# A router that reads the raw residual, with the norm's weights in its rows and the gathers in other places

## The chip, the cores and the metric

The kernel runs on one core of a Trainium2 chip. The metric is the time of one execution of the whole program on the device, in microseconds (us). The program before took 1477.9 us, the median of 3 runs (1473.82 to 1481.07).

## What is computed

One inference step of a two-layer decoder on 512 prompt tokens and 32 sample tokens (8 sequences of 4), all in float32, with a model width of 1024. Layer 0 mixes tokens with a gated linear recurrence, layer 1 with differential attention over a paged cache of 2048 keys per sequence. Each layer ends in the same way, and that end is what the change touches:

```python
h = h + mix                                              # mix = o @ w_o
h = h + hier_moe(rmsnorm(h, norm_ffn_w[l]), ...)

def rmsnorm(x, w, eps=NORM_EPS):
    y = xf * lax.rsqrt(jnp.mean(xf * xf, axis=-1, keepdims=True) + eps)
    return y * w

def hier_moe(h, w_group, w_sub, w_gate, w_up, w_down):
    pg = softmax(hf @ w_group)                           # 4 groups
    gidx, gprob = argmax(pg), max(pg)
    sub_all = einsum('btd,gde->btge', hf, w_sub)         # 4 experts in each group
    sub = sub_all of the chosen group
    vals, idx = lax.top_k(sub, 2)                        # two experts for a token
    w2 = softmax(vals) * gprob
    ...                                                  # 16 experts, gate, up, silu, down
```

A token's logit is the sum over features d of h[d] * r * w[d] * router[d, n], where r is the token's inverse root of the mean square and w the norm's weight. The argmax and the top two pick the experts; the experts themselves work on the normed token.

## The kernel before, in words

Tokens lie in five tiles: four of 128 prompt tokens (t = 0 to 3) and one of the 32 sample tokens (t = PT = 4). `MixOut` is the end of a layer's mixing: it projects the mixed tokens, adds them to the residual `h`, norms the sum, computes the router's 20 logits and picks the experts. It takes the tiles in the order ORDER = (0, 1, PT, 2, 3); i counts places in that order, so the sample tile is i = 2 and the last is i = 4. `Experts` follows, with 16 experts one after the other. Both classes run once per layer: in the trace the first layer's `MixOut` is at about 375 to 486 us (its normed tokens lie in the tile `hgrn_v`), the second's at about 1162 to 1273 us (`moe_xs`).

Every engine has its own instruction list, written out by hand, and runs it in order. Semaphores join them: `projected`, `added`, `n_xs`, `n_turned`, `n_out_v`, `n_out_a`, `logit`, `picked`, `placed`, `selected` and so on count tiles that have passed a step. For a tile the steps are these. TensorE (PE) turns the gated tile (`turn`), projects it in two halves of 512 columns (`project`, L1440, L1443 for the sample tile). VectorE (DVE) adds each half to `h` (`add`, L1365). ScalarE (ACT) squares and sums `h` (`squares`) and takes the root (`root`). DVE makes the inverse root (`inverse_root`, L324 to L328) and writes the normed tile `xs` (`norm`, L1379), with the features in another order, so that chunk c holds every eighth feature. PE turns `xs` (`norm_turn`, L1452), DVE and ACT copy the halves out of the banks (`norm_out`, L1387 and L1312), and PE multiplies by the router's rows (`logits`, L1463). DVE picks the two experts in 16 small operations (`pick`, L1121 to L1136), PE counts the places by a triangular matrix (`place`, L1474 and L1477), and DVE turns the counts into slots (`slots`, L1144 to L1152). With the slots known, GpSimd scatters the tile's rows of `xs` to memory for the experts 1 to 15, and PE gathers the rows of expert 0 at once by a matmul with a selection matrix (`gather`, L1227), so that `Experts` can begin with its first `gate_up` (L1739) as soon as the last tile's gather is copied out.

The steps of neighbouring tiles are interleaved by hand in the bodies of `vector`, `scalar` and `tensor`. On PE the pass of tile i is: first half of the projection, turn of tile i + 1, place of i - 2, norm_turn of i - 1, half of the second projection, logits of i - 1, the rest of the second projection. On DVE it is: norm of i - 1, add, turned_out of i + 1, slots of i - 2, norm_out and pick of i - 1, add. What is left for the last tile stands behind the loop.

The SyncE queue (SP) loads the norm's weights, the router and three experts' weights at the beginning of the stage (`load_ahead`); the gate and up weights of experts 3 and 4 follow when the last projection is done, their down weights, which lie on `xT`, when the last logits are done.

## Time and profile before

| | before |
|---|---|
| median of 3 runs | 1477.9 us (1473.82 to 1481.07) |
| the profiled execution | 1483.33 us, span 1481.5 us |
| PE busy | 1305.9 us, 88% |
| DVE busy | 726.8 us, 49% |
| ACT busy | 410.8 us, 28% |
| mean granted clock of PE | 0.934 |
| HBM traffic | 302.61 MB read, 43.52 MB written |

The profile lists one execution. The span is the time from its first to its last instruction; some 1.8 us of the execution lie around it. A busy share is the share of the span in which an engine works. A row of the timeline gives a start, a duration, the engine, the line, the operation with its output and inputs, and in square brackets how long the engine had been idle and who released it; a float32 matmul or its weight load may appear as more than one record, so "x16" stands for 8 matmuls with their loads or parts. The granted clock is 1.00 at 2.4 GHz and 0.50 at 1.2 GHz.

### The profile page before, as it was taken

To read this page: it belongs to the slowest core of one execution; us is meant where nothing else is said; L and a number is where in the kernel's file an instruction comes from. 1 tells how busy PE (TensorE), PEld (TensorE's weight loads), DVE (VectorE), ACT (ScalarE), POOL (GpSimd) and SP (SyncE) were. 2 spreads that over 40 slices of the span, in tenths; PEclk is the share of its full clock that TensorE was granted. 3 is DMA by queue.
4 is the path that set the end of the run, shared out by engine and by line. 5 is a ranking of instruction groups with operands and counts; after the bars stand their busy time and mean duration, and the time that the engine had idled before them with its cause. 6 is when DMAs were issued, how large, how long until landed. Compare 5 with 4: busy or idle time off the path is not lost. (4 is left out here: it accounts for less than half of the span.)

```text
span 1481.5 us, 29946 instructions
## 1 busy us (share of the span) xinstructions
PE 1305.9 (88%) x11855; PEld 769.3 (52%) x11855; DVE 726.8 (49%) x1881; ACT 410.8 (28%) x1098; POOL 176.3 (12%) x247
## 2 busy tenths in 40 slices
PE   6999999998799998966999989858778699998897
PEld 3445555565366654534555545435554355755542
DVE  3445777676565311137353544368875565321123
ACT  3024445353210211133213121234546211121112
POOL 2002233222010000013021100100100001000002
PEclk9999999999898899987999999988998799799998
DMA  6150435223714899994455989899999622899925
GB/s 231 58 149 14 134 112 169 73 77 132 285 54 170 306 363 346 320 326 163 150 201 223 341 316 351 320 410 405 406 385 346 235 96 89 335 371 343 327 73 192
DMA packets 133278, 348.15 MB, mean 235 GB/s; under 512 B 22491, under 2 KB 52366, under 8 KB 124942
## 3 DMA queue, kind: packets, MB, share of 16 engines
q1 hardware_dynamic: 115906, 313.63, 59.3%
q0 software_dynamic: 4992, 17.83, 3.3%
q10 hardware_dynamic: 12236, 14.72, 3.0%
q8 instruction: 97, 1.59, 0.5%
q14 instruction: 47, 0.39, 0.1%
HBM read 302.61 MB, written 43.52 MB: 234 GB/s over the span
## 5 line engine op out<-in xcount | busy, mean ns | idle before, releaser
L409 PE MATMUL bank<-wring,xT 128*128 128x512 f32 x448 | 200.0, 601 | 0.0
L409 PEld LDWEIGHTS bank<-wring,xT 128*128 128x128 f32 x448 | 84.1, 192 | 100.2 <-issue 100.1
L1440 PE MATMUL bank<-wring,xT 128*128 128x512 f32 x256 | 120.1, 623 | 2.0 <-DVE xT L1360 2.0
L883 PE MATMUL bank<-xT,wring 128*128 128x512 f32 x256 | 113.5, 601 | 3.9 <-DVE hgrn_g L707 3.9
L2798 DVE STREAM_TRANSPOSE attn_k_pages<-attn_k_pages 128x1024 f32<-128x1024 f32 x64 | 77.6, 1232 | 46.5 <-DMA attn_k_pages<-cache_k 45.8
L883 PEld LDWEIGHTS bank<-xT,wring 128*128 128x128 f32 x256 | 48.7, 193 | 65.1 <-issue 59.6
L1440 PEld LDWEIGHTS bank<-wring,xT 128*128 128x128 f32 x256 | 49.6, 200 | 59.9 <-issue 59.8
L2798 DVE STREAM_TRANSPOSE wring<-wring 128x1024 f32<-128x1024 f32 x44 | 52.7, 1224 | 46.2 <-DMA wring<-cache_k 46.1
L785 DVE COPY_PREDICATED gla_att<-level_masks,bank 128x512 f32<-128x512 int32 x48 | 35.1, 731 | 71.8 <-PE bank L903 71.8
L2315 PE MATMUL bank<-xT,wring 128*128 128x512 f32 x128 | 56.9, 597 | 0.0
L903 PE MATMUL bank<-gla_qe,gla_ke 128*128 128x128 f32 x384 | 49.7, 285 | 0.0
L1662 DVE TENSOR_TENSOR hgrn_g<-hgrn_g,bank 128x128 f32<-128x128 f32 x32 | 7.8, 284 | 83.7 <-ACT hgrn_g L1613 83.7
L1662 DVE TENSOR_TENSOR attn_qo<-attn_qo,bank 128x128 f32<-128x128 f32 x32 | 7.8, 284 | 83.0 <-ACT attn_qo L1613 83.0
L903 PEld LDWEIGHTS bank<-gla_qe,gla_ke 128*128 128x128 f32 x384 | 46.2, 196 | 3.1 <-DVE gla_att L785 2.7
L569 ACT ACTIVATE gla_diff<-gla_diff 128x512 f32<-128x512 f32 (+1 forms) x48 | 30.6, 638 | 57.5 <-DVE gla_diff L750 48.4
L1620 ACT ACTIVATE moe_norm_w<-bank 128x512 f32<-128x512 f32 x32 | 19.1, 597 | 84.7 <-PE bank L1768 84.7
L2921 ACT ACTIVATE attn_shared<-attn_shared,pa_stat 128x128 f32<-128x128 f32 (+2 forms) x64 | 35.2, 556 | 14.5 <-DVE pa_stat L2781 14.5
L2675 PE MATMUL bank<-attn_k_pages,sa_q 128*32 128x128 f32 x1024 | 32.4, 281 | 7.6 <-DVE sa_red L2807 7.6
L844 POOL TENSOR_TENSOR gla_ke<-gla_k,gla_diff 128x256 f32<-128x256 f32 x40 | 32.1, 803 | 53.4 <-ACT gla_diff L569 53.4
L2315 PEld LDWEIGHTS bank<-xT,wring 128*128 128x128 f32 x128 | 23.7, 190 | 27.8 <-issue 27.8
L2605 POOL TENSOR_SCALAR attn_shared<-attn_shared 128x512 f32<-128x512 f32 x8 | 11.9, 1491 | 218.5 <-DVE pa_stat L2781 140.4
L2775 DVE CUSTOM_DVE_ANT_0 attn_shared<-bank,attn_shared 128x128 f32<-128x128 f32 (+2 forms) x64 | 27.5, 479 | 18.8 <-PE bank L2639 14.4
(460 smaller groups left out, 2388.1 us busy)
## 6 DMA issues: line engine op xcount, KB each, us to landing
attn_k_pages<-cache_k SPq DMA_DIRECT2D x64, 512.0 KB, 7.7
wring<-cache_v SPq DMA_DIRECT2D x52, 512.0 KB, 7.7
attn_shared<-cache_v SPq DMA_DIRECT2D x44, 512.0 KB, 5.6
wring<-cache_k SPq DMA_DIRECT2D x44, 512.0 KB, 7.1
moe_wd<-moe_w_down SPq DMA_DIRECT2D x20, 1024.0 KB, 14.5
wring<-moe_w_gate SPq DMA_DIRECT2D x18, 1024.0 KB, 11.6
wring<-moe_w_up SPq DMA_DIRECT2D x18, 1024.0 KB, 15.8
wring<-a_w_in SPq DMA_DIRECT2D x16, 1024.0 KB, 10.6
```

The costliest lines, as they stand in the source:

```text
L409: last = nc.tensor.matmul(bank[:, :], xT[:, c, cols(t)], w[:, c, :], start=(c == 0), stop=(c == DC - 1))
L569: nc.scalar.activation(diff[i % 2][:, 0:w], diff[i % 2][:, 0:w], ACT.Exp).then_inc(exp_ready, 1)
L785: nc.vector.copy_predicated(A[:, :, :], bcast(k.levelmask[:, i, :].bitcast(I32), 1, [P, PT, P]), k.ps[3 + i % 2][:, :].rearrange("p (c n) ...
L844: nc.gpsimd.tensor_tensor(blocks(KE[j][:, :], size)[:, :, lo], blocks(kk[:, 0:SEQ], size)[:, :, lo], blocks(diff[j % 2][:, 0:SEQ], size)[: ...
L883: last = nc.tensor.matmul(bank[:, :], lhsT, k.xT[:, c, 0:SEQ], start=(c == 0), stop=(c == DC - 1))
L903: last = nc.tensor.matmul(k.ps[3 + i % 2][:, part], KE[i][:, part], QE[i][:, part], start=True, stop=True)
L1440: last = nc.tensor.matmul(bank[:, :], k.xT[:, c, cols(t)], w[:, c, :], start=(c == 0), stop=(c == DC - 1))
L2315: last = nc.tensor.matmul(bank[:, :], w[:, c, (t % 4) * P:(t % 4 + 1) * P], k.xT[:, c, 0:SEQ], start=(c == 0), stop=(c == DC - 1))
L2675: last = nc.tensor.matmul(out.rearrange("p (r x) -> p r x", r=GROUP), Q[b % 2][:, h, i, :], keys.K[s][:, :, at:at + QUAD], start=(i == 0), ...
L2775: last = nc.vector.tensor_tensor_reduce(out=PS[n % NS][:, c, at:at + w], in0=P_SCORE[c][:, at:at + w], in1=bias[h % 2][:, (PT - 1 - i) * P ...
L2798: nc.vector.transpose(page, page).then_inc(keys_turned, 1)
L2921: last = nc.scalar.activation(part, part, ACT.Exp, bias=s[:, x, 2 + c:3 + c], accum_out=s[:, x, 4 + c:5 + c])
```

## The change

The logits are computed from `h` itself. The norm's weights are multiplied into the router's rows once per layer (`router_scaled`), from a copy of the weights that lies by feature (`norm_column`, one more DMA on SP), and the token's inverse root is multiplied into the logits when `pick` reads them from the bank. `norm_turn` therefore waits for the add of `h` and no longer for `xs`, and reads `h` with a step of eight elements. `norm` still writes `xs`, for the scatter and the gathers, and these now wait for it by `n_xs`. For the last tile `norm_out` moves on DVE into the middle of `norm`. On PE gather 1 moves ahead of the second half of the last projection, and gather 2 behind the last logits.

```diff
--- before.py
+++ after.py
@@ -1029,6 +1029,7 @@
         part = FF // P * D
         self.WD = [sb(f"wd{i}", [P, FF // P, D])[:, :, :] for i in range(EARLY)] + \
                   [late[:, i * part:(i + 1) * part].rearrange("p (c n) -> p c n", n=D) for i in range(EXPERT_SLOTS - EARLY)]
+        self.norm_column = sb("norm_column", [P, DC])
         self.gu_in = [sem(f"gate_up_landed{i}") for i in range(EXPERT_SLOTS)]
         self.d_in = [sem(f"down_landed{i}") for i in range(EXPERT_SLOTS)]
         self.norm_in, self.router_in = sem("norm_landed"), sem("router_landed")
@@ -1038,6 +1039,7 @@
         a, layer = self.a, self.layer
         sp.dma_start(self.norm[:, :], a["norm_ffn_w"][layer].partition_broadcast(P)).then_inc(self.norm_in, 16)
         by_feature = lambda x: x.rearrange("(p c) n -> p c n", c=DC)
+        sp.dma_start(self.norm_column[:, :], a["norm_ffn_w"][layer].rearrange("(p c) -> p c", c=DC)).then_inc(self.router_in, 16)
         sp.dma_start(self.router[:, :, 0:GROUPS], by_feature(a["moe_w_group"][layer])).then_inc(self.router_in, 16)
         for g in range(GROUPS):
             sp.dma_start(self.router[:, :, GROUPS + EPG * g:GROUPS + EPG * (g + 1)], by_feature(a["moe_w_sub"][layer, g]))\
@@ -1109,7 +1111,7 @@
         ch(self.nc.vector.memset(self.counts[:, 1, :], 1.0))
         dve.wait_ge(self.cleared, 5)
 
-    def pick(self, dve, ch, i, t, bank):
+    def pick(self, dve, ch, i, t, bank, root):
 
         TS, STT, G, E = self.nc.vector.tensor_scalar, self.nc.vector.scalar_tensor_tensor, GROUPS, EXPERTS
         r = slice(0, rows(t))
@@ -1118,7 +1120,7 @@
         key, sub = self.work[r, 0, 0, :], self.work[r, 1, 0, :]
         reduce_max = lambda out, in_: ch(self.nc.vector.tensor_reduce(out=out, in_=in_, op=ALU.max, axis=AX.X))
         dve.wait_ge(self.logit, i + 1)
-        ch(self.nc.vector.tensor_copy(L, bank[r, t * 32:t * 32 + G + E]))
+        ch(TS(L, bank[r, t * 32:t * 32 + G + E], root[r, :], None, ALU.mult))
         reduce_max(best[0], L[:, 0:G])
         ch(STT(out=key[:, 0:G], in0=L[:, 0:G], scalar=best[0], in1=self.fall[r, 0:G], op0=ALU.is_equal, op1=ALU.mult))
         reduce_max(first, key[:, 0:G])
@@ -1247,10 +1249,10 @@
         self.stats, self.mean = sb("stats", [P, 4, NT, HEADS]), sb("mean", [P, 6, NT])
         self.by_head = lambda ap: ap.rearrange("p (h n) -> p h n", n=P)
         names = ("squared", "summed", "averaged", "seeded", "gated", "turned", "out_act", "out_dve", "projected", "added",
-                 "norm_squared", "norm_mean", "norm_root", "norm_xs", "norm_turned", "norm_out_act", "norm_out_dve")
+                 "norm_squared", "norm_mean", "norm_root", "norm_xs", "norm_turned", "norm_out_act", "norm_out_dve", "router_ready")
         (self.squared, self.summed, self.averaged, self.seeded, self.gated, self.turned, self.out_a, self.out_v, self.projected,
          self.added, self.n_squared, self.n_mean, self.n_root, self.n_xs, self.n_turned, self.n_out_a,
-         self.n_out_v) = (k.sem(f"{tag}_{n}") for n in names)
+         self.n_out_v, self.router_ready) = (k.sem(f"{tag}_{n}") for n in names)
 
     def flat(self, i, sample):
 
@@ -1276,6 +1278,7 @@
         self.k.order_n["gpsimd"] = ch.n
         for i, t in enumerate(ORDER):
             pool.wait_ge(routing.slots_ready, i + 1)
+            pool.wait_ge(self.n_xs, i + 1)
             for j in range(TOPK):
                 offset = bass.IndirectOffsetOnAxis(ap=routing.scatter_i[0:rows(t), j, t:t + 1], axis=0)
                 pool.indirect_dma_start(self.slots_x, offset, self.xs[0:rows(t), t, :], None).then_inc(routing.sent, 16)
@@ -1372,6 +1375,8 @@
             dve.wait_ge(self.n_squared, 2 * i + 2)
             nc.vector.tensor_scalar(m[2], m[1], m[0], EPS, ALU.add, ALU.add).then_inc(self.n_mean, 1)
             dve.wait_ge(self.n_mean, i + 1)
+            if i == NT - 1:
+                norm_out(i)
             dve.wait_ge(self.n_root, i + 1)
             inverse_root(dve, ch, nc, m[2], m[3], m[4], m[5])
             if i == 0:
@@ -1385,6 +1390,15 @@
             dve.wait_ge(self.n_turned, i + 1)
             src = k.ps[2][:, :].rearrange("p (c n) -> p c n", c=half)[:, :, 0:rows(t)]
             nc.vector.tensor_copy(k.xT[:, 0:half, cols(t)], src).then_inc(self.n_out_v, 1)
+
+        def pick(i):
+            routing.pick(dve, ch, i, ORDER[i], logit_bank, self.mean[:, 5, ORDER[i]:ORDER[i] + 1])
+
+        def router_scaled():
+            dve.wait_ge(self.moe.router_in, 16 * (2 + GROUPS))
+            router = self.moe.router[:, :, :]
+            nc.vector.tensor_tensor(router, router, bcast(self.moe.norm_column[:, :], 2, [P, DC, GROUPS + EXPERTS]), ALU.mult)\
+                .then_inc(self.router_ready, 1)
 
         route = lambda step, i, bank: step(dve, ch, i, ORDER[i], bank)
         head_means(False)
@@ -1402,16 +1416,17 @@
             if i >= 2:
                 route(routing.slots, i - 2, pos_bank)
             if i:
+                if i == 1:
+                    router_scaled()
                 norm_out(i - 1)
-                route(routing.pick, i - 1, logit_bank)
+                pick(i - 1)
             else:
                 for later in range(2, NT):
                     scale(later)
             add(i, 1)
         route(routing.slots, NT - 2, pos_bank)
         norm(NT - 1)
-        norm_out(NT - 1)
-        route(routing.pick, NT - 1, logit_bank)
+        pick(NT - 1)
         route(routing.slots, NT - 1, pos_bank)
         k.order_n["vector"] = ch.n
 
@@ -1447,16 +1462,17 @@
 
         def norm_turn(i):
             t = ORDER[i]
-            pe.wait_ge(self.n_xs, i + 1)
+            pe.wait_ge(self.added, 2 * i + 2)
+            by_chunk = k.h[0:rows(t), t, :].rearrange("p (q c) -> p c q", c=DC)
             for c in range(DC):
                 last = nc.tensor.transpose(k.ps[2 + c // half][:, (c % half) * P:(c % half) * P + rows(t)],
-                                           self.xs[0:rows(t), t, c * P:(c + 1) * P], k.ident[0:rows(t), 0:rows(t)])
+                                           by_chunk[:, c, :], k.ident[0:rows(t), 0:rows(t)])
             last.then_inc(self.n_turned, 1)
 
         def logits(i):
             t = ORDER[i]
             if i == 0:
-                pe.wait_ge(moe.router_in, 16 * (1 + G))
+                pe.wait_ge(self.router_ready, 1)
             pe.wait_ge(self.n_out_v, i + 1)
             pe.wait_ge(self.n_out_a, i + 1)
             for c in range(DC):
@@ -1479,6 +1495,7 @@
 
         def gather(i):
             pe.wait_ge(routing.selected, i + 1)
+            pe.wait_ge(self.n_xs, i + 1)
             return gather_tokens(nc, k.ps[0:2], self.xs, routing.select, ORDER[i], i == 0, i == NT - 1)
 
         whole, first, second = range(DC), range(half), range(half, DC)
@@ -1500,12 +1517,12 @@
                 logits(i - 1)
             if i == NT - 1:
                 gather(0)
+                gather(1)
             project(i, 1, w[1], second)
         place(NT - 2)
-        gather(1)
-        gather(2)
         norm_turn(NT - 1)
         logits(NT - 1)
+        gather(2)
         gather(3)
         place(NT - 1)
         gather(NT - 1).then_inc(routing.gathered, 1)
```

On PE, at the end of `MixOut` in the first layer, before (from the first gather on; `hgrn_v` is `xs` here):

```order
L1227 MATMUL bank<-moe_select,hgrn_v 128x96 x8
L1440 MATMUL bank<-wring,xT 128x512 x4
L1474 MATMUL bank<-moe_both,moe_tri 128x16
L1477 MATMUL bank<-moe_both_sum,moe_onesq 128x16
L1227 MATMUL bank<-moe_select,hgrn_v 128x96 x16
L1452 MATMUL bank<-ident,hgrn_v 128x128 x8
L1463 MATMUL bank<-moe_router,xT 128x20 x8
L1227 MATMUL bank<-moe_select,hgrn_v 128x96 x8
L1474 MATMUL bank<-moe_both,moe_tri 128x16
L1477 MATMUL bank<-moe_both_sum,moe_onesq 128x16
L1227 MATMUL bank<-moe_select,hgrn_v 128x96 x8
```

and now:

```order
L1229 MATMUL bank<-moe_select,hgrn_v 128x96 x16
L1455 MATMUL bank<-wring,xT 128x512 x4
L1490 MATMUL bank<-moe_both,moe_tri 128x16
L1493 MATMUL bank<-moe_both_sum,moe_onesq 128x16
L1468 MATMUL bank<-ident,h 128x128 x8
L1479 MATMUL bank<-moe_router,xT 128x20 x8
L1229 MATMUL bank<-moe_select,hgrn_v 128x96 x16
L1490 MATMUL bank<-moe_both,moe_tri 128x16
L1493 MATMUL bank<-moe_both_sum,moe_onesq 128x16
L1229 MATMUL bank<-moe_select,hgrn_v 128x96 x8
```

Sixteen gather matmuls (two tiles) now stand ahead of the last four matmuls of the projection, none between it and the last transposes, and sixteen between the last logits and the last place.

On DVE, at the same place, from the end of the slots of tile i = 3 on, before:

```order
L1152 TENSOR_TENSOR moe_both_sum<-moe_both_sum,moe_both 128x16
L1373 TENSOR_SCALAR out_mean<-out_mean 128x1
L324 RECIPROCAL out_mean<-out_mean 128x1
L325 TENSOR_TENSOR out_mean<-out_mean 128x1
L326 TENSOR_TENSOR out_mean<-out_mean 128x1
L327 TENSOR_SCALAR out_mean<-out_mean 128x1
L328 TENSOR_TENSOR out_mean<-out_mean 128x1
L1379 SCALAR_TENSOR_TENSOR hgrn_v<-h,out_mean,moe_norm_w 128x128x8
L1387 COPY xT<-bank 128x4x128
L1121 COPY moe_logits<-bank 128x20
```

and now:

```order
L1154 TENSOR_TENSOR moe_both_sum<-moe_both_sum,moe_both 128x16
L1376 TENSOR_SCALAR out_mean<-out_mean 128x1
L1392 COPY xT<-bank 128x4x128
L324 RECIPROCAL out_mean<-out_mean 128x1
L325 TENSOR_TENSOR out_mean<-out_mean 128x1
L326 TENSOR_TENSOR out_mean<-out_mean 128x1
L327 TENSOR_SCALAR out_mean<-out_mean 128x1
L328 TENSOR_TENSOR out_mean<-out_mean 128x1
L1384 SCALAR_TENSOR_TENSOR hgrn_v<-h,out_mean,moe_norm_w 128x128x8
L1123 TENSOR_SCALAR moe_logits<-bank,out_mean 128x20
```

The copy of the turned tile (L1392) now stands ahead of the inverse root and of the writing of `xs` (L1384). In the passes of the tiles i = 1 to 4 the list of DVE is as before, but for the product L1400, once, ahead of the first tile's copy.

## Rows read from the trace of the kernel before

**Rows 1.** The page, busy time of PE (us, share of the span, instructions).
```profile
PE 1305.9 (88%) x11855; PEld 769.3 (52%) x11855; DVE 726.8 (49%) x1881; ACT 410.8 (28%) x1098; POOL 176.3 (12%) x247
```
**Rows 2.** Timeline of PE, second layer, middle (start us, us, engine, line ...).
```profile
1198.61 1.86 PE L1463 MATMUL bank<-moe_router,xT 128*128 128x20 f32 x16
...
1209.05 1.09 PE L1452 MATMUL bank<-ident,moe_xs 128*128 128x128 f32 x8 [2.02 <-DVE moe_xs L1379]
1210.07 1.08 PE L1443 MATMUL bank<-wring,xT 128*32 128x128 f32 x32
1212.60 1.96 PE L1463 MATMUL bank<-moe_router,xT 128*128 128x20 f32 x16 [1.45 <-DVE xT L1387]
1214.49 1.45 PE L1443 MATMUL bank<-wring,xT 128*32 128x128 f32 x32
1215.88 8.40 PE L1440 MATMUL bank<-wring,xT 128*128 128x512 f32 x16
```
**Rows 3.** Timeline of DVE, second layer, same stretch.
```profile
1204.04 0.68 DVE L1365 TENSOR_TENSOR h<-h,bank 128x512 f32<-128x512 f32 x1
...
1207.03 1.97 DVE L1379 SCALAR_TENSOR_TENSOR moe_xs<-h,out_mean,moe_norm_w 128x1024 f32<-128x1024 f32 x1
...
1211.86 0.68 DVE L1387 COPY xT<-bank 128x512 f32<-128x512 f32 x1
```
**Rows 4.** Timeline of PE, first layer, the same steps.
```profile
423.11 1.96 PE L1452 MATMUL bank<-ident,hgrn_v 128*128 128x128 f32 x8 [2.02 <-DVE hgrn_v L1379]
...
426.75 1.96 PE L1463 MATMUL bank<-moe_router,xT 128*128 128x20 f32 x16
...
429.65 7.13 PE L1440 MATMUL bank<-wring,xT 128*128 128x512 f32 x16
```
**Rows 5.** Windows: length, busy us of each engine, PEclk, DMA share, GB/s.
```profile
1215.00:1220.00 5.00, 5.00 (x31) 2.41 (x20) 3.79 (x18) 0.68 (x2) 0.00 (x0) 0.66 0.28 111
1260.00:1265.00 5.00, 5.00 (x24) 5.00 (x24) 1.21 (x7) 0.00 (x0) 0.00 (x0) 0.50 1.00 408
```
**Rows 6.** Timeline of PE, second layer, from the last projection to the experts.
```profile
1252.85 3.95 PE L1227 MATMUL bank<-moe_select,moe_xs 128*128 128x96 f32 x32
1258.06 1.09 PE L1452 MATMUL bank<-ident,moe_xs 128*128 128x128 f32 x8 [1.26 <-DVE moe_xs L1379]
1259.94 3.60 PE L1463 MATMUL bank<-moe_router,xT 128*128 128x20 f32 x16 [0.78 <-DVE xT L1387]
1263.37 3.71 PE L1227 MATMUL bank<-moe_select,moe_xs 128*128 128x96 f32 x16
1267.25 0.61 PE L1474 MATMUL bank<-moe_both,moe_tri 128*128 128x16 f32 x2 [0.17 <-DVE moe_both L1136]
...
1273.48 5.14 PE L1739 MATMUL bank<-moe_wgu,attn_qo 128*64 128x256 f32 x32 [0.56 <-DVE attn_qo L1656]
```
**Rows 7.** Timeline of DVE, second layer, same stretch.
```profile
1252.69 0.69 DVE L1365 TENSOR_TENSOR h<-h,bank 128x512 f32<-128x512 f32 x1 [1.70 <-PE bank L1440]
...
1255.08 0.16 DVE L324 RECIPROCAL out_mean<-out_mean 128x1 f32<-128x1 f32 x1 [0.34 <-ACT out_mean L1306]
...
1256.04 1.97 DVE L1379 SCALAR_TENSOR_TENSOR moe_xs<-h,out_mean,moe_norm_w 128x1024 f32<-128x1024 f32 x1
...
1263.58 0.18 DVE L1121 COPY moe_logits<-bank 128x20 f32<-128x20 f32 x1 [3.69 <-PE bank L1463]
```
**Rows 8.** Lines L1379, L1824 and L1177: duration ns min/median/max, starts, forms.
```profile
L1379 DVE SCALAR_TENSOR_TENSOR moe_xs<-h,out_mean,moe_norm_w x5: 1966/1995/2003, 1189.9 to 1256.0; 128x1024 f32<-128x1024 f32 x5
...
L1824 DVE SCALAR_TENSOR_TENSOR h<-hgrn_v,stat,h x5: 1267/1285/1285, 671.4 to 699.3; 128x1024 f32<-128x1024 f32 x4, 32x1024 f32<-32x1024 f32 x1
...
L1177 DVE TENSOR_TENSOR moe_big<-moe_counts,moe_count x2: 342/342/343, 500.3 to 1286.3; 128x176 f32<-128x176 f32 x2
```
**Rows 9.** Timeline of DVE, second layer, ahead of the first tile's copy.
```profile
1195.37 0.69 DVE L1387 COPY xT<-bank 128x512 f32<-128x512 f32 x1 [0.73 <-PE bank L1452]
```
**Rows 10.** Waits of PE in the second layer's experts (us in total, times, longest).
```profile
PE bank L1716 <- DMA attn_qo<-slots_x: 9.8, 6, 3.0
```

## The prediction

> **What bounds the kernel now.** I read the page first: PE is busy 88% of the span [rows 1], so the change can gain only where PE waits, or where it runs below its full clock. Then the timeline of PE through both passes of `MixOut`, because the change is there alone, then DVE's over the same stretches, to see who releases PE, then the windows for the granted clock. I quote the second layer; the first has the same steps with the same waits but for one.
>
> Two places matter. In the middle, at the sample tile, PE waits 2.02 us for the normed tile before it turns tile 1, and 1.45 us for DVE's copy before the logits of tile 1 [rows 2]. At the end PE turns the last tile after a wait of 1.26 us for `xs`, and DVE then waits 3.69 us for the logits, before the pick, the place, the slots and the last gather lead to the experts [rows 6, 7]. The clock goes down at both. It is 0.66 of full on average from 1215 to 1220 us and 0.50 from 1260 to 1265 us [rows 5]. Logits take 1.86 us at the full clock and 3.60 us at half [rows 2, 6]; eight gather matmuls take half of 3.95, 1.97 us, at full and 3.71 us at half [rows 6].
>
> **The change part by part: the middle.** The transposes of tile 1 wait now for the add of `h`, which ends at 1204.04 + 0.68 = 1204.72 us [rows 3]. PE was free for them at 1209.05 - 2.02 = 1207.03 us, so the wait of 2.02 us is gone. But the logits of tile 1 need DVE's copy, and on DVE nothing has moved ahead of it: `xs` is written at 1207.03, the sample tile's adds, a copy and the slots of tile 0 follow, and the copy ends at 1211.86 + 0.68 = 1212.54 us [rows 3]. The logits began at 1212.60 us [rows 2] and must begin there again. So the two waits become one, of 3.4 us: 1207.03, then 1.0 of transposes, then 1.1 of projection, then nothing till 1212.60. The gain of waits is zero; what is late next is the copy.
>
> What can differ is the clock behind that wait. At half rate the logits cost 3.60 - 1.86 = 1.74 us more, the second half of the sample tile's projection at most its 1.08 us again, and the next eight matmuls up to 8.40 - 7.13 = 1.27 us [rows 2, 4, 6]: 4.1 us a layer. The second layer pays 0.10 + 0.37 + 1.27 = 1.74 us of it already [rows 2]. The first pays 0.10: its clock fell at the transposes (1.96 us instead of 1.09) and was back before the matmuls (7.13 us), while DVE was the one waited for [rows 2, 4]. With one long wait just ahead of the logits instead of two short ones around busy work, I expect the low clock to fall on the logits more often. Bounds: +2.4 and +4.0 us in the two layers above, -1.7 us (the second layer's loss gone) below. I take half of the upper ends, **+3.2 us** for both layers, as the second layer's rows show a loss of near that half.
>
> **The end.** Gather 1 now stands ahead of the last four matmuls of the projection. It needs nothing, so it costs its 1.97 us there, and the last add begins at 1252.69 + 1.97 = 1254.66 and ends at 1255.35 us [rows 6, 7]. The transposes begin there and end at 1256.5 (1.09). The slots and the mean take DVE to 2.39 us after the add began, less 0.34 of waiting for the root: 1254.66 + 2.05 = 1256.7 [rows 7]. The copy (0.69) ends at 1257.4, ACT's half beside it, and the logits begin at 1257.5 us instead of 1259.94. The inverse root takes 1256.04 - 1255.08 = 0.96 us and the writing of `xs` 1.97 [rows 7], so DVE is ready to pick at 1260.4 us. The logits end at 1259.4 at full clock or 1261.1 at half, so the pick begins 3.2 or 2.5 us before the 1263.58 of [rows 7].
>
> Then comes the catch. Between the logits and the last place stand two gathers instead of one. The pick takes 1267.25 - 1263.58 = 3.67 us [rows 6, 7], to 1264.1. At full clock the gathers (3.95) end at 1263.4 and the place gains the whole **3.2 us**. With all at half they end at 1261.1 + 7.42 = 1268.5, and the place is **1.3 us later** than 1267.25. With the logits at full and the gathers at half it is 1259.4 + 7.42 = 1266.8, 0.4 us earlier. The row nearest to this place is the clock of 0.50 from 1260 us on [rows 5]; the new logits would be over by then, so I take -0.4 us a layer, **-0.8 us** for both, and keep -3.2 and +1.3 as ends.
>
> **The rest.** The product of the router's 160 columns costs near 0.34 us (128x176, [rows 8]), once a layer, in the 0.73 us in which DVE waits ahead of that copy [rows 9]; without that cover it would be 0.34 us. The multiply in place of the copy of 20 logits costs nothing: it is one operation of the same size. One more small DMA stands ahead of the router's on SP, more than 30 us before its first use. The gate and up weights of experts 3 and 4 start 2 us later and their down weights about 2.4 us earlier; they are needed two experts on. No bound for them is needed beyond 0.5 us either way.
>
> The transposes read `h` with a step of eight elements. No row shows PE reading so. The nearest pair is on DVE: 1.995 us for 1024 elements written with a step (L1379) against 1.285 us without (L1824) [rows 8], a factor of 1.55. On PE's 1.09 us that would be +0.6 us a tile; tile 1's is hidden in the wait, the last has 0.2 us to spare, so some 2 us a layer. PE's loads may run in the shadow of its matmuls, so zero is the other end, and I take zero. "Advanced Engine Details and Errata" of the Trainium skill (section SBUF Cachelines) says that full speed needs at least two hits on a line of 16 bytes; the step here is 32 bytes. By that rule every read would pay, which is the rival C below; L1379 against L1824 agrees with it for DVE [rows 8], and no run here shows it for PE.
>
> A shift at the end of `MixOut` passes through the experts whole as long as PE leads there. PE waits 9.8 us in the second layer's experts for their rows [rows 10], which a shift of the start may lengthen or shorten by a us or so.
>
> **Sum.** +3.2 - 0.8 + 0 = +2.4 us on the profiled execution's 1483.3 us (span 1481.5 and 1.8 around it), 1485.7 us. The median of the runs lies 5.4 us below the profiled execution, so I forecast **1480 us**, which is no change: a measurement of this kernel can tell about 0.5%, 7.4 us.
>
> **The rivals.**
> A, the forecast: waits merge, the end gains little, 1475 to 1485 us.
> B, faster: PE's work at the end is denser, and the clock is back during the two gathers. Then each layer gains 3.2 us at the place and 1.7 us on the last gather (3.71 against 1.97), 9.8 us in all; with the +3.2 of the middle the time is 1471 us. With the clock full in the middle and through the first expert too it could reach 1463. For it: sixteen gather matmuls in one piece where there were eight. Against: PE ran gathers, place and gathers from 1263 us and stayed at half [rows 5, 6].
> C, the strided read costs the factor 1.55: +4 us, 1484 us. For it DVE's rows, against it that weight loads overlap matmuls.
> D, slower: the half clock begins before the logits in both places. Its price is the upper ends, 2.4 + 4.0 in the middle and 2 x 1.3 at the end, 9.0 us: 1487 us, with C on top 1491. It decides from the point where the last gathers end after the pick, 3.67 us after DVE is ready. For it: the second layer's two drops. Against it: the logits at the end start 2.4 us earlier, nearer to dense work.
>
> **How the numbers follow.** A 0.50, B 0.20, C 0.15, D 0.15. The time is that of A, 1480 us. The range 1469 to 1489 reaches into B and D. Below 1470.5 us lies two thirds of B: faster 0.14. Above 1485.3 lie D and a small part of C: slower 0.18. Same 0.68.
>
> **What would show it.** In the profile of the changed kernel: the wait of L1468 for DVE gone in the middle, and one wait of L1479 of more than 3 us for the copy L1392; the projection after it slower than 7.13 us per eight matmuls, or not; the last pick beginning about 5 us after the end of the last add (10.2 us before); the place L1490 released by the pick (gain kept) or by the gathers (gain lost); eight transposes of L1468 at 1.09 us at full clock, or near 1.7 (C). I am wrong if the logits of tile 1 begin earlier than DVE's list allows, if the clock keeps full through both ends, or if the experts' waits for their rows change by more than a few us.

## The result, and the profile after

| | before | after |
|---|---|---|
| median, 20 runs each, side by side | 1479.82 us (1470.63 to 1487.22) | 1488.56 us (1480.40 to 1496.74) |
| ratio, 95% interval | | 1.0060 (1.0040 to 1.0079) |
| a second series (32 runs before, 9 after) | 1479.56 us | 1486.89 us, ratio 1.0063 (1.0035 to 1.0091) |
| the profiled execution | 1483.33 us, span 1481.5 | 1481.76 us, span 1480.0 |
| PE busy | 1305.9 us | 1303.9 us |

The change makes the kernel slower by 0.6%, some 9 us. The forecast was 1480 us and no change, with a range of 1469 to 1489 us: the time lies 0.4 us inside the upper end of the range, and the change is not nil. The two profiled executions say the opposite, 1.6 us faster. The profiled execution after was one of the fastest of its 20 (6.8 us under their median), the one before lay 3.5 us above the median of its kind. What the change does must therefore be read stretch by stretch, and the total from the medians.

The page of the kernel after, busy time of each engine, answers to [rows 1]:

```profile
PE 1303.9 (88%) x11855; PEld 773.0 (52%) x11855; DVE 724.1 (49%) x1883; ACT 412.4 (28%) x1098; POOL 178.6 (12%) x247
```

**The middle.** The timeline of PE of the kernel after, second layer (start us, us, engine, line, operation, idle time before and releaser), answers to [rows 2]:

```profile
1203.85 1.09 PE L1445 MATMUL bank<-ident,attn_qo 128*128 128x128 f32 x8
...
1204.92 1.12 PE L1468 MATMUL bank<-ident,h 128*128 128x128 f32 x8
1205.97 1.08 PE L1458 MATMUL bank<-wring,xT 128*32 128x128 f32 x32
1210.85 3.60 PE L1479 MATMUL bank<-moe_router,xT 128*128 128x20 f32 x16 [3.80 <-DVE xT L1392]
1214.39 1.94 PE L1458 MATMUL bank<-wring,xT 128*32 128x128 f32 x32
1216.26 8.87 PE L1455 MATMUL bank<-wring,xT 128*128 128x512 f32 x16
1224.96 1.04 PE L1445 MATMUL bank<-ident,attn_qo 128*128 128x128 f32 x8
```

The timeline of DVE of the kernel after, same stretch, answers to [rows 3]:

```profile
1205.14 2.11 DVE L1384 SCALAR_TENSOR_TENSOR moe_xs<-h,out_mean,moe_norm_w 128x1024 f32<-128x1024 f32 x1
...
1210.12 0.68 DVE L1392 COPY xT<-bank 128x512 f32<-128x512 f32 x1
```

The wait of the transposes is gone, and the logits wait 3.80 us in one piece for the copy, which stands where it stood on DVE. Everything behind that wait starts at half clock: logits 3.60 us (1.96 in [rows 2, 4]), the rest of the sample tile's projection 1.94 us (1.45 before), the next matmuls 8.87 us (8.40 in [rows 2], 7.13 in [rows 4]). From the turn at the top of the fence to the next turn it is 21.11 us, where it was 18.31; in the first layer 19.93, where it was 16.76. Together **+6.0 us**: 5.6 us of it behind the start of the logits (3.0 and 2.6), 0.3 us because the logits start 0.1 and 0.2 us later after the turn.

**The end.** PE of the kernel after, second layer, from gather 0 to the second expert, answers to [rows 6]:

```profile
1248.47 3.79 PE L1229 MATMUL bank<-moe_select,moe_xs 128*128 128x96 f32 x32
1252.10 3.62 PE L1455 MATMUL bank<-wring,xT 128*128 128x512 f32 x8
...
1256.51 1.16 PE L1468 MATMUL bank<-ident,h 128*128 128x128 f32 x8 [0.43 <-DVE h L1368]
1258.68 1.93 PE L1479 MATMUL bank<-moe_router,xT 128*128 128x20 f32 x16 [1.02 <-DVE xT L1392]
1260.54 7.24 PE L1229 MATMUL bank<-moe_select,moe_xs 32*128 32x96 f32 x32
1267.57 0.50 PE L1490 MATMUL bank<-moe_both,moe_tri 128*128 128x16 f32 x2
...
1269.12 3.73 PE L1229 MATMUL bank<-moe_select,moe_xs 128*128 128x96 f32 x16 [0.62 <-DVE moe_select L1147]
...
1273.70 5.68 PE L1756 MATMUL bank<-moe_wgu,attn_qo 128*64 128x256 f32 x32 [0.56 <-DVE attn_qo L1673]
...
1283.61 0.88 PE L1733 MATMUL bank<-ident,attn_qo 96*128 96x96 f32 x8 [2.35 <-DMA attn_qo<-slots_x]
```

DVE of the kernel after, the end of the last pick and the slots, answers to [rows 7]:

```profile
1264.72 0.17 DVE L1138 TENSOR_TENSOR moe_both<-moe_hot 128x16 f32<-128x16 f32 x1
1268.54 0.17 DVE L1146 COPY moe_pos<-bank 128x16 f32<-128x16 f32 x1 [3.64 <-PE bank L1493]
```

The windows of the kernel after (length, busy us of each engine, PEclk, DMA share, GB/s), middle and end, answer to [rows 5]:

```profile
1210.00:1215.00 5.00, 4.15 (x28) 4.07 (x32) 1.23 (x6) 0.00 (x0) 2.04 (x2) 0.50 0.52 209
1260.00:1265.00 5.00, 5.00 (x26) 4.80 (x26) 4.37 (x17) 0.00 (x0) 0.10 (x1) 0.57 1.01 369
```

The last logits run at full clock now (1.93 us, 3.60 in [rows 6]), but the clock falls behind them, and the two gathers take 7.24 us where 3.95 would do at full clock ([rows 6]). The pick is done at 1264.9 us and the place starts only at 1267.57: the gathers hold it. From the start of gather 0 to the first expert's gate and up it is 25.23 us (26.30 before), in the first layer 26.22 (26.86). Together **-1.7 us**.

**The experts.** Before the experts can load their rows of tokens, the last tile must be scattered to memory: SyncE waits for `sent`, the landing of all scatters. So three things matter on the DMA side: the burst of weights for experts 3 and 4 (gate and up, then down), the last scatter, and the rows. SyncE's queue (SPq) and GpSimd (POOL) of the kernel before, second layer:

```profile
1252.68 0.33 SPq L1053 DMA_DIRECT2D wring<-moe_w_gate  x1
...
1263.57 0.94 SPq L1059 DMA_DIRECT2D xT<-moe_w_down  x2
1271.11 0.95 POOL L1281 DMA_INDIRECT slots_x<-moe_xs,moe_scatter_i  x1 [0.30 <-issue]
1275.75 0.81 SPq L1556 DMA_DIRECT2D attn_qo<-slots_x  x2
```

and of the kernel after:

```profile
1255.75 0.33 SPq L1055 DMA_DIRECT2D wring<-moe_w_gate  x1
...
1260.64 1.09 SPq L1061 DMA_DIRECT2D xT<-moe_w_down  x2
1271.33 0.96 POOL L1284 DMA_INDIRECT slots_x<-moe_xs,moe_scatter_i  x1 [0.31 <-issue]
1280.21 0.81 SPq L1573 DMA_DIRECT2D attn_qo<-slots_x  x2
```

The rows start 23.1 us after the burst before and 24.5 us after it now (24.5 and 24.1 in the first layer). The burst hangs on `projected`, and gather 1 now stands ahead of the last projection, so the burst starts 18.0 us before the first gate and up, where it was 20.8. The down weights hang on the last logits and follow 4.9 us after the burst's start instead of 10.9. So the last scatter meets the weights: it was issued 18.4 us after the burst's start and is now issued 15.6 us after it, the DMA share from 1272 to 1277 us is 1.01 where it was 0.67, and from the last scatter's issue to the rows it takes 8.9 us instead of 4.6. The rows start 6.5 us after PE has begun the first expert (2.3 before), and PE waits 2.35 us for them at L1733, a wait that the kernel before does not have there.

### The profile page after: what moved, and what is told of

Its sections match the earlier page's. It is cut to its first block and busy times, and to the rows that moved or that the text cites. A ratio compares the mean times of both kernels' runs of the same rounds, so it can differ in the third digit from the quotient of the medians.

```text
span 1480.0 us, 29970 instructions
## 1 busy us (share of the span) xinstructions
PE 1303.9 (88%) x11855; PEld 773.0 (52%) x11855; DVE 724.1 (49%) x1883; ACT 412.4 (28%) x1098; POOL 178.6 (12%) x247
## 5 line engine op out<-in xcount | busy, mean ns | idle before, releaser
L2692 PE MATMUL bank<-attn_k_pages,sa_q 128*32 128x128 f32 x1024 | 35.6, 297 | 9.9 <-DVE sa_red L2824 9.9
L1637 ACT ACTIVATE moe_norm_w<-bank 128x512 f32<-128x512 f32 x32 | 19.1, 598 | 79.9 <-PE bank L1785 79.9
L2692 PEld LDWEIGHTS bank<-attn_k_pages,sa_q 128*32 128x32 f32 x1024 | 31.8, 120 | 13.9 <-issue 12.9
## 6 DMA issues: line engine op xcount, KB each, us to landing
moe_wd<-moe_w_down SPq DMA_DIRECT2D x20, 1024.0 KB, 13.4
wring<-moe_w_gate SPq DMA_DIRECT2D x18, 1024.0 KB, 11.7
wring<-a_w_in SPq DMA_DIRECT2D x16, 1024.0 KB, 10.8
```

The lines of the kernel that those rows point to most:

```text
L2692: last = nc.tensor.matmul(out.rearrange("p (r x) -> p r x", r=GROUP), Q[b % 2][:, h, i, :], keys.K[s][:, :, at:at + QUAD], start=(i == 0), ...
```

## The experiments

Each kernel is measured beside the kernel before on the same chip; e1 to e4, e5 to e8 and e9 to e12 are three series on three chips. The stretches are read from one profiled execution each; all columns but the ratio are in us. Middle: from the turn of tile i = 3 to the next turn. End: from gather 0 to the first gate and up. Experts: from there to the start of the last down matmuls. The last column is the measured ratio less 1, times 1480, with its interval.

| kernel | middle, two layers | end, two layers | experts | ratio | measured, us |
|---|---|---|---|---|---|
| before | 35.07 | 53.16 | 336.2 | 1 | |
| after | 41.04 | 51.45 | 334.8 | 1.0060 | +8.9 (5.9 to 11.7) |
| after again (e9) | 40.91 | 51.59 | 335.9 | 1.0063 | +9.3 (5.2 to 13.5) |
| busy wait (e1) | 37.00 | 51.56 | 341.1 | 1.0043 | +6.4 (3.4 to 9.3) |
| wait for xs (e2) | 36.78 | 51.01 | 339.2 | 1.0008 | +1.2 (-2.5 to 5.0) |
| early copy (e3) | 29.78 | 50.85 | 341.7 | 0.9998 | -0.3 (-4.3 to 3.6) |
| downs late (e4) | 42.39 | 50.26 | 340.2 | 1.0086 | +12.7 (8.7 to 16.6) |
| gathers back (e5) | 39.83 | 50.34 | 334.0 | 1.0006 | +0.9 (-3.3 to 4.9) |
| gathers alone (e6) | 33.41 | 64.50 | 337.5 | 1.0059 | +8.7 (4.0 to 13.5) |
| both (e7) | 29.74 | 46.79 | 334.7 | 0.9927 | -10.8 (-14.9 to -6.8) |
| turn contiguous (e8) | 40.75 | 50.76 | 339.7 | 1.0033 | +4.9 (0.7 to 9.0) |
| copy, old gathers (e10) | 32.77 | 48.98 | 337.6 | 0.9964 | -5.3 (-8.4 to -2.2) |
| both, contiguous (e11) | 29.70 | 45.52 | 339.8 | 0.9945 | -8.1 (-12.6 to -3.7) |
| end waits for xs (e12) | 29.75 | 60.19 | 325.1 | 0.9980 | -3.0 (-6.5 to 0.6) |

**e1, PE kept busy in the merged wait.** Seven dummy matmuls, whose result nobody reads, fill the wait ahead of the logits of tile 1.

```diff
             project(i, 1, w[1], first)
+            if i == 2:
+                for _ in range(7):
+                    nc.tensor.matmul(k.ps[6][:, 256:512], k.xT[:, 0, 0:P], w[1][:, 0, 0:256], start=True, stop=True)
             if i:
```

> The changed kernel, with seven matmuls of 256 columns put on TensorE into the one long wait ahead of the logits of tile i = 1; their results are read by nobody. Nothing else moves. The theory (the merged wait of 3.8 us lets the clock fall, and the logits and the projection behind it pay): logits back to 1.86 us from 3.60, the second half of the sample tile's projection 1.08 from 1.94, the next eight matmuls 7.13 instead of 7.68 and 8.87, so 3.1 to 4.3 us less in each layer, about 7 us less than the changed kernel, near the kernel before (ratio about 1.001). The rival (the loss is in how h is read, or in the experts' late rows) expects no gain, ratio still 1.006, or more if the seven matmuls delay the logits.

PE's timeline of this kernel, second layer:

```profile
1208.41 3.29 PE L1518 MATMUL bank<-wring,xT 128*128 128x256 f32 x14
1212.30 2.12 PE L1479 MATMUL bank<-moe_router,xT 128*128 128x20 f32 x16 [0.59 <-DVE xT L1392]
```

The logits start as late after the turn (7.0 us, 7.00 in after) but take 2.12 us instead of 3.60, and the middle is 4.0 us shorter in the two layers. So at least two thirds of what the merged wait costs in the middle is the clock behind it. I had expected 7 us; the low clock did not go, it came later: in the second layer the sample tile's projection still took 1.94 us, in the first the next eight matmuls took 8.77 us. In the median only 2.5 us show, and the intervals of e1 and after overlap; the experts of this profiled execution are long (341.1 us).

**e2, the transposes wait for xs again.** Raw router and all else as changed, but for the tiles 0 to 3 in turn order `norm_turn` starts when it started before.

```diff
-            pe.wait_ge(self.added, 2 * i + 2)
+            pe.wait_ge(*((self.added, 2 * i + 2) if i == NT - 1 else (self.n_xs, i + 1)))
```

> The changed kernel, but the turns of all tiles except the last wait for xs again as in the kernel before, though they still read h. The theory: the wait at the sample tile falls apart again into one of about 2.0 us ahead of the transposes and one of 0 to 1.5 us ahead of the logits, and the time from the turn of tile 3 to the next turn goes from 19.9 and 21.1 us back to between 16.8 and 18.3 us; some 5 us less than the changed kernel, ratio about 1.002. The rival that the step of eight elements costs the time expects the same rows as in the changed kernel, ratio 1.006.

PE's timeline of this kernel, second layer:

```profile
1214.23 1.16 PE L1468 MATMUL bank<-ident,h 128*128 128x128 f32 x8 [2.07 <-DVE moe_xs L1384]
...
1217.78 1.96 PE L1479 MATMUL bank<-moe_router,xT 128*128 128x20 f32 x16 [1.38 <-DVE xT L1392]
```

The two short waits are back, the logits take 1.96 us, and the middle is 36.8 us. The ratio falls from 1.006 to 1.0008, and the two intervals do not touch. A wait that was removed from PE is put back, and the kernel is faster: e1 and e2 agree on the middle.

**e3, the copy moved to where the transposes end.** For tile 1 (i = 1) the copy is issued ahead of the write of `xs` on DVE, and right behind the root on ACT.

```diff
             inverse_root(dve, ch, nc, m[2], m[3], m[4], m[5])
+            if i == 1:
+                norm_out(i)
...
-                norm_out(i - 1)
+                if i != 2:
+                    norm_out(i - 1)
```

> The changed kernel, with the copies of turned tile i = 1 (on VectorE and ScalarE) moved ahead of the writing of xs and of the sample tile's adds, as the change did for the last tile only. The theory: what holds the logits of tile 1 is the place of the copy in VectorE's list; the wait of 3.8 us goes to about 1 us, logits at 1.86 us, projection at full clock, 4 us of wait and 3 to 4 of clock gained in each layer, less what VectorE's later adds then cost: 8 to 14 us less than the changed kernel, ratio 0.997 to 1.001. The rival (VectorE is the bound there anyway, its 16 pick operations and adds follow) expects the wait to come back one step later, ahead of the next projection or turn, with a gain under 3 us.

PE's timeline of this kernel, second layer:

```profile
1206.12 1.08 PE L1463 MATMUL bank<-wring,xT 128*32 128x128 f32 x32
1207.13 1.96 PE L1484 MATMUL bank<-moe_router,xT 128*128 128x20 f32 x16
...
1211.22 7.10 PE L1460 MATMUL bank<-wring,xT 128*128 128x512 f32 x16 [1.12 <-ACT xT L1297]
```

The wait for the copy is gone; what is late next is ACT's half of the next gated tile (L1297, `turned_out`), 1.12 us ahead of its projection. The middle is 14.17 us here, 4.1 less than before. It was DVE's order that held the logits, and the raw router is what permits the other order. Still the whole kernel is only level with before (0.9998): 7.6 us are gained in middle and end, and the experts of this execution take 5.5 us more.

**e4, the down weights later.** The down weights of experts 3 and 4 are issued behind the rows of experts 1 and 2.

```diff
-        sp.wait_ge(self.routing.logit, NT)
-        for e in range(EARLY, EXPERT_SLOTS):
-            moe.load_down(sp, e, e)
...
             load_x(e)
+        for e in range(EARLY, EXPERT_SLOTS):
+            moe.load_down(sp, e, e)
```

> The changed kernel, with the down weights of experts 3 and 4 (2 MB) issued behind the token rows of experts 1 and 2 instead of ahead of the last scatter. The theory: in the changed kernel weights issued 3 us later on one side and 5 us earlier on the other crowd the last scatter, the rows of experts 1 and 2 are issued at 1280.2 instead of 1275.8 us, and PE waits 0.7 and 2.3 us for them in the first expert, with a slow clock after it. With the change undone this wait is gone: 1 to 4 us less than the changed kernel, ratio 1.003 to 1.005. The rival (the DMA engines are full in the experts, so the bytes only move) expects the wait to return at experts 3 to 8, and a ratio of 1.006.

The rows now start 19.0 and 19.1 us after the burst and only 3.7 and 3.4 us after the last scatter (7.6 and 8.9 in after), and the wait in the first expert is gone. So it was the down weights, issued ahead of the last scatter, that made its landing late. But PE's waits for rows over all experts are 11.3 and 11.8 us (9.8 and 11.0 in after), and the ratio is 1.0086, not lower; its interval overlaps that of after. That the bytes left out of the burst only delay later rows fits this, but was not tested by itself.

**e5, the gathers back.** The changed kernel with gathers 1 and 2 between the place of i = 3 and the last transposes, as before.

```diff
                 gather(0)
-                gather(1)
             project(i, 1, w[1], second)
         place(NT - 2)
+        gather(1)
+        gather(2)
         norm_turn(NT - 1)
         logits(NT - 1)
-        gather(2)
         gather(3)
```

> The changed kernel with the gathers of tiles 1 and 2 (in turn order) back where they stood: after the place of the fourth tile and ahead of the last tile's transposes. The raw router stays. Theory (middle and end are separate losses): the middle keeps its 19.9 and 21.1 us from turn to turn, since nothing there is touched; at the end the last projection ends 1.85 us earlier relative to the first gather, only one gather stands between the logits and the last place, the place is released by the pick, and the x rows of experts 1 and 2 come earlier against PE, so the wait in the first expert shrinks. From the first gather to the first expert's gate and up: 24 to 25.5 us a layer, where it was 26.2 and 25.2. Ratio 1.002 to 1.005, against 1.006 for the whole change. Rival (the end's new order is no loss, all of it is the middle): ratio stays at 1.006 and the span from the first gather is no shorter.

PE's timeline of this kernel, second layer:

```profile
1257.07 1.16 PE L1468 MATMUL bank<-ident,h 128*128 128x128 f32 x8
1259.08 3.60 PE L1479 MATMUL bank<-moe_router,xT 128*128 128x20 f32 x16 [0.85 <-DVE xT L1392]
1262.51 3.71 PE L1229 MATMUL bank<-moe_select,moe_xs 128*128 128x96 f32 x16
1266.44 0.61 PE L1490 MATMUL bank<-moe_both,moe_tri 128*128 128x16 f32 x2 [0.22 <-DVE moe_both L1138]
```

The transposes have no wait at all now, and the place is released by the pick. The wait for rows in the first expert is 1.11 and 1.91 us (0.67 and 2.35 in after), so it did not shrink in both layers as expected. The middle keeps its loss (39.8 us), the end is 50.3 us, 1.1 us less than with the change's order, and the kernel is level with before (1.0006). Its interval does not touch that of after. The distance, some 8 us, is more than the 2.3 us that the two stretches give; the difference of the medians holds more than I can point to.

**e6, the gathers alone.** The kernel before, with the change's order of gathers and nothing else.

```diff
                 gather(0)
+                gather(1)
             project(i, 1, w[1], second)
         place(NT - 2)
-        gather(1)
-        gather(2)
         norm_turn(NT - 1)
         logits(NT - 1)
+        gather(2)
         gather(3)
```

> The kernel before, with only the places of the gathers changed as in the change (gathers 0 and 1 in the last projection, 2 and 3 after the last logits). The turns still read xs. Theory: the middle keeps its 16.8 and 18.3 us; at the end the last add comes 1.97 us later, xs later by the same, the two gathers behind the logits run at half clock (7.3 us), and the x rows of experts 1 and 2 come late. From the first gather to gate and up 27 to 29 us a layer, where it was 26.9 and 26.3; ratio 1.001 to 1.004. Rival (the gathers' places cost nothing): ratio 0.999 to 1.001 with the span from the first gather as before.

PE's timeline of this kernel, second layer:

```profile
1262.94 1.97 PE L1452 MATMUL bank<-ident,moe_xs 128*128 128x128 f32 x8 [5.06 <-DVE moe_xs L1379]
1265.70 3.60 PE L1463 MATMUL bank<-moe_router,xT 128*128 128x20 f32 x16 [0.79 <-DVE xT L1387]
1269.23 7.38 PE L1227 MATMUL bank<-moe_select,moe_xs 32*128 32x96 f32 x32
```

The end is 32.25 us in either layer: 5.4 and 5.95 us longer than before, where I had expected 27 to 29 us in all. Nothing is left to cover the write of `xs`, PE waits 5.06 us ahead of the transposes, and all behind runs at half clock. The order of gathers and the raw router belong together: on this order the raw router takes 13.0 us from the two ends (64.5 to 51.5) and puts 7.6 us on the middles (33.4 to 41.0); yet the medians of e6 and after are alike. Two more things are to be read here. The rows are not late, against my expectation: they start 1.0 to 1.1 us after the gate and up, and PE does not wait for them in the first expert. And the middle, which this kernel has as before, took 33.41 us, where it took 35.07 in the profile before: so much an untouched middle differs between two executions. All five middles with the merged wait lie at 39.8 us or more.

**e7, both mended.** e3's early copy, and one gather in each gap: gather 0 in the projection, gather 1 between the last transposes and the last logits, where PE waits for the copy, gather 2 ahead of the place, 3 and 4 behind it.

```diff
                 gather(0)
-                gather(1)
             project(i, 1, w[1], second)
         place(NT - 2)
         norm_turn(NT - 1)
+        gather(1)
         logits(NT - 1)
         gather(2)
-        gather(3)
         place(NT - 1)
+        gather(3)
         gather(NT - 1).then_inc(routing.gathered, 1)
```

> The changed kernel with two edits: the copies of the tile behind the sample tile are issued ahead of the write of xs on DVE and right behind the root on ACT, and at the end one gather stands in the last projection, one between the last transposes and the last logits (where PE waits for the copy), one between the logits and the place, two behind it. Theory (the middle's waits and the end's late weights and late place are what the change costs): middle 15.6 and 14.2 us from turn to turn as with the early copy alone, end 23 to 25 us from the first gather to gate and up, ratio 0.996 to 0.999, faster than both kernels. Rival (the stream of weights and x rows sets when the experts end): what is gained ahead of the experts comes back as longer waits for x rows there, ratio 1.000 to 1.001, with more than 12 us of those waits a layer.

PE's timeline of this kernel, second layer, the end:

```profile
1246.19 1.89 PE L1484 MATMUL bank<-moe_router,xT 128*128 128x20 f32 x16
1248.01 2.58 PE L1229 MATMUL bank<-moe_select,moe_xs 32*128 32x96 f32 x16
1251.89 0.60 PE L1495 MATMUL bank<-moe_both,moe_tri 128*128 128x16 f32 x2 [1.29 <-DVE moe_both L1138]
...
1252.76 7.02 PE L1229 MATMUL bank<-moe_select,moe_xs 128*128 128x96 f32 x32
...
1260.63 3.67 PE L1761 MATMUL bank<-moe_wgu,attn_qo 128*64 128x256 f32 x32 [0.70 <-DVE attn_qo L1678]
...
1268.63 0.88 PE L1738 MATMUL bank<-ident,attn_qo 96*128 96x96 f32 x8 [2.45 <-DMA attn_qo<-slots_x]
```

This is the kernel with the lowest median of the study: 1470.90 us (1466.96 to 1481.40), ratio 0.9927 (0.9899 to 0.9954), better than before and after. It beat my expectation of 0.996 to 0.999. Full clock at the logits and for a part of gather 2, the place released by the pick, the wait for the slots covered by gather 3, and the first gate and up at 3.67 us instead of 5.68. The wait for the rows in the first expert stays (2.45 us): the last scatter is issued 13.0 us after the burst's start and the rows start 9.3 us after it, so with a shorter end the rows are what is late next.

**e8, the transposes read neighbours.** The changed kernel with the features laid over the partitions the other way, so that a chunk of `h` is contiguous; router and norm column are loaded to match.

```diff
-        by_feature = lambda x: x.rearrange("(p c) n -> p c n", c=DC)
+        by_feature = lambda x: x.rearrange("(c p) n -> p c n", c=DC)
...
-            by_chunk = k.h[0:rows(t), t, :].rearrange("p (q c) -> p c q", c=DC)
+            by_chunk = k.h[0:rows(t), t, :].rearrange("p (c q) -> p c q", c=DC)
```

> The changed kernel with features laid over partitions the other way: each transpose reads 128 neighbouring elements of h (no step of eight), and the router's rows and the norm's column are loaded to match, in smaller pieces. All else as changed. Theory (the strided read is a small, real cost): eight transposes take 1.09 us instead of 1.12 to 1.16 and the sample tile's 0.68 instead of 1.07, each one record instead of two, some 0.6 us a layer, of which tile 1's is hidden; ratio 0.0005 to 0.001 below the change's 1.006. Rival (the step costs nothing and the two records are only how it is recorded): durations of groups unchanged, ratio 1.006.

All records of the transposes in the kernel after (duration in ns, least, median and most):

```profile
L1468 PEld LDWEIGHTS bank<-ident,h x80: 180/194/254, 409.5 to 1257.3; 128*128 128x128 f32 x64, 32*128 32x128 f32 x16
L1468 PE MATMUL bank<-ident,h x80: 269/276/375, 409.5 to 1257.4; 128*128 128x128 f32 x64, 32*128 32x32 f32 x16
```

and in this kernel:

```profile
L1468 PEld LDWEIGHTS bank<-ident,h x80: 133/140/224, 407.8 to 1258.4; 128*128 128x128 f32 x64, 32*128 32x128 f32 x16
L1468 PE MATMUL bank<-ident,h x80: 220/272/330, 407.8 to 1258.5; 128*128 128x128 f32 x64, 32*128 32x32 f32 x16
```

The step costs 54 ns in each weight load, and the matmul hides nearly all of it: eight transposes take 1.09 us instead of 1.16, the sample tile's 0.68 instead of 1.06. That is some 0.5 us a layer outside middle and end, and little within them. My expectation's "one record instead of two" was a misreading: there are 80 records in both. The ratio, 1.0033, cannot be told apart from after's 1.006.

**e9, the changed kernel again.**

> The changed kernel itself, beside the next three on one chip, so that its distance from the kernel with the gathers put back (1.0006, interval 0.9978 to 1.0033, in an earlier series) can be read in its own series. Theory (the places of the gathers cost something that one profiled execution does not show in full: the traces give 1.1 us at the end of one layer and nothing at the other): ratio 1.004 to 1.007 again. Rival (most of that distance was scatter): 1.001 to 1.003.

The ratio is 1.0063 (1.0035 to 1.0091), so the loss is no scatter. Middle and end repeat the first profile to within 0.2 us.

**e10, early copy with the old gathers.** e7 with the gathers as in e5.

```diff
-        norm_turn(NT - 1)
         gather(1)
-        logits(NT - 1)
         gather(2)
-        place(NT - 1)
+        norm_turn(NT - 1)
+        logits(NT - 1)
         gather(3)
+        place(NT - 1)
```

> The fastest kernel so far (copies early, one gather between the last transposes and the last logits; 0.9927) with the gathers in the places they had before the change. Theory (the two edits add): the middle stays at 15.6 and 14.2 us from turn to turn, the end is 25.2 us from the first gather to gate and up as with the gathers put back, where the fastest has 23.4; ratio 0.995 to 0.998. Rival (the early copy is all that matters): 0.992 to 0.994.

0.9964 (0.9943 to 0.9985), as the sum of the two edits had it. The end is 24.16 and 24.82 us against 23.35 and 23.44 in e7, so e7's order of the gathers, with one in the gap ahead of the logits, is worth 2.2 us in the two layers. The middle was not as short as expected (17.16 and 15.61 us): the matmuls behind the 1.13 us wait for ACT took 10.09 and 8.54 us, where e7 had 8.49 and 7.11 behind the same wait. How long the clock stays low behind a wait of this length differs between executions.

**e11, both, contiguous.**

> The fastest kernel so far with the transposes reading neighbouring elements of h. Theory: 1.09 us for eight transposes and 0.68 for the sample tile's, about 0.5 us a layer on the path, ratio 0.990 to 0.993, not to be told apart from 0.9927 by the time but by the groups' durations. Rival (moving the router's rows in pieces of a few bytes delays something on SP): 0.994 or more, with a new wait for the router's rows or for the weights issued behind them.

0.9945 (0.9915 to 0.9975), not to be told apart from e7. The middle and the end are the shortest of all (75.2 us together), but PE waits 3.84 us in the first expert of the first layer, and the experts take 5.1 us more than in e7. The wait itself does not need the router's small pieces: the rows start 21.9 us after the burst there as in e7 (22.0), but PE comes to the first gate and up 16.5 us after the burst instead of 17.9. What makes up the rest of the 5.1 us is open.

**e12, the end waits for xs.** e7, but the last tile's transposes wait for `xs`, and DVE's copy stands behind the write.

```diff
             pe.wait_ge(self.added, 2 * i + 2)
+            if i == NT - 1:
+                pe.wait_ge(self.n_xs, i + 1)
...
-            if i == NT - 1:
-                norm_out(i)
...
         norm(NT - 1)
+        norm_out(NT - 1)
         pick(NT - 1)
```

> The fastest kernel so far, but the last tile's transposes wait for xs again (and DVE's copy stands behind the write of xs again), so that at the end the raw router brings nothing. Theory (the raw router's gain at the end is the write of xs, the inverse root and the full clock behind them): PE waits some 5 us for xs ahead of the last transposes, the clock falls to half there, logits take 3.60 us, and the stretch from the first gather to gate and up is 28 to 30 us where it was 23.4; ratio 1.000 to 1.003. Rival (the order of the gathers alone makes the short end): 24 to 25.5 us and a ratio of 0.993 to 0.996.

PE's timeline of this kernel, second layer:

```profile
1248.90 1.95 PE L1474 MATMUL bank<-ident,h 128*128 128x128 f32 x8 [5.15 <-DVE moe_xs L1386]
1250.64 3.10 PE L1229 MATMUL bank<-moe_select,moe_xs 128*128 128x96 f32 x16
```

and the last scatter and the rows:

```profile
1263.09 0.95 POOL L1284 DMA_INDIRECT slots_x<-moe_xs,moe_scatter_i  x1 [0.30 <-issue]
...
1267.72 0.81 SPq L1579 DMA_DIRECT2D attn_qo<-slots_x  x2
```

The end grows by 13.4 us in the two layers, to 30.1 us in each, as the theory had it; but the logits did not pay: behind the gather in the gap (3.10 us, 1.92 in e7) they took 1.89 us, where I had expected 3.60. The 13.4 us are the price of this wait in e7's order of the gathers, which leaves nothing to cover it. They are not what the raw router is worth at the end over the kernel before, which covers the wait with two gathers: that is at most 53.16 - 46.79 = 6.4 us.

The ratio goes only from 0.9927 to 0.9980, 7.8 us (with both intervals, some 2 to 13 us), less than expected, since the experts of the profiled execution take 9.6 us less: the wait of the first expert is gone, and PE's waits for rows are 6.9 and 7.4 us where e7 has 11.1 and 9.7. The last scatter shows why. In e7 it is issued 13 us after the burst's start and the rows follow 8.9 and 9.3 us behind it. Here it is issued 19.7 us after the burst's start, and the rows follow 4.4 and 4.6 us behind it, 0.3 to 0.5 us before the gate and up. So PE is 6.7 us sooner at the experts in e7, counted from the burst, and the rows only 2.1 us (22.0 and 22.3 us after the burst against 24.2 and 24.3).

## Why the prediction was near in its range and wrong in its steps

The likeliest case, no change at 1480 us, did not come. The measured time, 1488.56 us, is that of the rival D (1487 us), and the change is slower by slightly more than the 0.5% at which I drew the line. That the time lies within my range is owed to the width of the range. Point by point:

- **The gain of waits in the middle is zero, and the copy is late next.** Shown. The waits of 2.02 and 1.45 us became one of 3.80 (forecast 3.4), and e3 shows that the copy's place on DVE's list was what held the logits: with the copy moved the wait vanished.
- **The clock behind that wait, +3.2 us for both layers.** This is the step that failed: +5.6 was measured behind the start of the logits (+3.0 and +2.6), and +6.0 for the whole middle. I had the bounds, +4.0 and +2.4, from [rows 2, 4, 6], and took half of them because the second layer's rows showed a loss near half. But those rows were of short waits with dense work between them. The change takes away just that, and the two layers together paid most of the bound of 6.4. Every kernel with the merged wait (after, e4, e5, e8, e9) lost 4.8 us or more in the two layers against the profile before; e1, which fills it, and e2, which breaks it up, got 4.0 and 4.3 us back.
- **The end, -0.4 us a layer.** Held: -1.1 and -0.6. The logits at full clock (1.93 us; 2.79 in the first layer, halfway), the two gathers at half (7.24 us where I had 7.42), the pick done at 1264.9 us and the place held by the gathers: in the second layer each within 0.6 us of what I had worked out, counted from gather 0. The catch I had named, two gathers between logits and place, took away what the earlier pick gave. Of rival B one half came, the full clock at the logits, and it ended within the gathers. In e7, where a gather fills the gap ahead of the logits and one alone stands behind them, more of B's picture came true, and the place was held by the pick.
- **The strided read costs nothing.** Nearly. It costs 54 ns a load and 0.07 us in eight transposes, not the 0.6 us of rival C, but 0.38 us in the sample tile, which I had not priced. Together about 1 us in both layers lies outside middle and end. "Advanced Engine Details and Errata" of the Trainium skill (section SBUF Cachelines) asks for two hits on a line of 16 bytes for full speed. The weight loads agree with it in sign, 194 against 140 ns; the matmuls they lie beside hide it.
- **The experts' rows move by a us or so, and the weights need no bound beyond 0.5 us.** Too small, and wrong in kind. I priced when the weights are needed, and not what they do to the last scatter, for which the rows wait. One term was also worked out wrongly: I had the down weights about 2.4 us earlier, which is the earlier start of the logits; with the logits at full clock, as I took them, it is 4.1 us, and 3.9 and 4.2 us were measured, counted from gather 0. The burst now starts 2.4 and 2.9 us nearer to the first expert, its down weights follow at once, and the last scatter takes 7.6 and 8.9 us to the rows instead of 5.5 and 4.6: PE waits for them in the first expert, 2.35 and 0.67 us, and the whole of the waits for rows grows from 18.1 to 20.8 us. How much of it stays in the total is open. The experts of the two profiled executions of the changed kernel are no longer than before (334.8 and 335.9 against 336.2), those of e1, e2, e3, e4 and e8, which share its order of gathers, are 3 to 5.5 us longer.

The sum with what was measured is +6.0 in the middle, -1.7 at the end, +1 in the other transposes: +5.3 us. The medians say +8.9 and +9.3. The rest, 3.6 to 4.0 us, lies within their intervals or in the experts; the two profiled executions of the changed kernel, both faster than their medians, cannot settle it, and the middle of the kernel before (35.07 us here, 33.41 in e6) is itself uncertain by 1.7 us. D's total was right by a luck of parts: of its 6.4 us in the middle 5.6 were there, its 2.6 us at the end were not.

## What to carry to other kernels

Price a merged wait by the clock of what stands behind it, and at the bound if all the work behind it is on the path: two short waits with work between them can be cheaper than one of the same length, and filling or splitting the wait shows it at once. When a wait goes from an engine, look for the next instruction in the releasing engine's list that can move up with it; here the gain came only when the copy and the gathers were moved as well (ratio 0.9927 instead of 1.006). When a stretch is made shorter, ask what is issued at its beginning and must land at its end: the transfers do not become shorter with it (13.4 us of shorter ends were worth 7.8 us here), and a small transfer that others wait for is late if it is issued right behind large ones (8.9 us instead of 4.6 from the last scatter to the rows).
